# Convolution taps: two loads of 16 rows and 32-row transposes in place of one load of 31 rows and 31-row transposes

### What is the reference?

```python
CONV_E, CONV_WIDTH = 2048, 31

def _depthwise_causal_conv(y, w, b):            # w: a_dw_w, 31 x 2048
    out = lax.conv_general_dilated(
        y, w.reshape(CONV_WIDTH, 1, e).astype(y.dtype),
        window_strides=(1,), padding=[(CONV_WIDTH - 1, 0)],
        dimension_numbers=("NWC", "WIO", "NWC"), feature_group_count=e)
    return out + b.astype(y.dtype)

def _conformer_layer(x, norm_g, w_in, dw_w, dw_b, ln_g, ln_b, w_out):
    h = _rms_norm(x, norm_g)
    u = h @ w_in                                # w_in: 2048 x 6144
    a, b, z = jnp.split(u, 3, axis=-1)
    y = a * jax.nn.sigmoid(b)
    y = _depthwise_causal_conv(y, dw_w, dw_b)
    y = jax.nn.silu(_layer_norm(y, ln_g, ln_b))
    y = y * jax.nn.silu(z)
    return x + y @ w_out
...
```

### What was edited?

The taps come in two loads of 16 rows each, rows 0 to 15 of the weight into partitions 0 to 15 and rows 15 to 30 into partitions 16 to 31, so that row 15 is there twice. There are then fifteen small loads, and the last of them (the positions) goes behind unit 12. Each of the 16 transposes takes 32 rows, and ScalarE copies the columns 0 to 15 and 17 to 31 of each block in two instructions.

```diff
+N_SMALL = 15
 SMALL_AT, TABLES_AT = 5, 13
...
-                yield junk[0:TAPS, 0:D], t["a_dw_w"][0, :, :]
+                yield junk[0:KT, 0:D], t["a_dw_w"][0, 0:KT, :]
+                yield junk[KT:2 * KT, 0:D], t["a_dw_w"][0, TAPS - KT:TAPS, :]
                 yield lam_rows, t["b_lambda"].rearrange("o a d -> o (a d)").to_broadcast([P, 4 * DH])
                 yield pos_rows_i, t["positions_2"][0, :].rearrange("(t p) -> t p", p=P)
...
-                if 0 <= u - SMALL_AT < 7:
+                if 0 <= u - SMALL_AT < 8:
                     for dst, src in small[2 * (u - SMALL_AT):2 * (u - SMALL_AT) + 2]:
                         load_rows(dst, src)
...
-                    nc.scalar.activation(taps.rearrange("p a b -> p (a b)"), PS[:, 7, 0:KT * TAPS], ACT.Copy)\
+                    both = PS[:, 7, :].rearrange("p (k n) -> p k n", k=KT)
+                    nc.scalar.activation(taps[:, :, 0:KT], both[:, :, 0:KT], ACT.Copy)
+                    nc.scalar.activation(taps[:, :, KT:TAPS], both[:, :, 2 * KT + KT - TAPS:2 * KT], ACT.Copy)\
                         .then_inc(S["tables_ready"], 1)
...
-                    pe.wait_ge(S["rows_loaded"], 16 * 14)
+                    pe.wait_ge(S["rows_loaded"], 16 * N_SMALL)
...
-                        ins = T.transpose(PS[:, 7, k * TAPS:(k + 1) * TAPS], junk[0:TAPS, k * P:(k + 1) * P],
-                                          ident[0:TAPS, 0:TAPS])
+                        ins = T.transpose(PS[:, 7, k * 32:(k + 1) * 32], junk[0:32, k * P:(k + 1) * P],
+                                          ident[0:32, 0:32])
...
```

More of the change, by code:

```diff
@@ L342, in _ @@
                              .rearrange("k p n -> p k n")).then_inc(S[f"w{u % RAW}_loaded"], 16)
-                if 0 <= u - SMALL_AT < 7:
+                if 0 <= u - SMALL_AT < 8:
                     for dst, src in small[2 * (u - SMALL_AT):2 * (u - SMALL_AT) + 2]:
                         load_rows(dst, src)
-                    assert u != SMALL_AT + 6 or n_rows[0] == 16 * 14
+                    assert u != SMALL_AT + 7 or n_rows[0] == 16 * N_SMALL
                 if u == FIRST[C_SG]:
@@ L921, in lambda_and_angles @@
                 dve.wait_ge(S["consts_ready"], 2)
-                dve.wait_ge(S["rows_loaded"], 16 * 14)
+                dve.wait_ge(S["rows_loaded"], 16 * N_SMALL)
                 lam = lam_rows.rearrange("p (i j d) -> p i j d", i=2, j=2)
```

### Where does the old version spend its time?

The page is one execution under the profiler, slowest core; times in us unless marked ns, Lnnn a source line. Parts: engine busy times, 40 slices in busy tenths (PEclk is TensorE's granted clock), DMA queues, the critical chain, the costliest instruction groups (busy, mean ns, idle before and its releaser), DMA issues.

```text
span 1328.6 us, 16011 instructions
## 1 busy us (share of the span) xinstructions
PE 1308.2 (98%) x5887; PEld 1033.9 (78%) x5887; DVE 839.5 (63%) x1309; ACT 773.8 (58%) x1288; POOL 6.1 (0%) x51
## 2 busy tenths in 40 slices
PE   8999999999999999999999999999999999999996
PEld 7765555567888888888888887889888888888885
DVE  5689999987655665445576675555744445566544
ACT  5577788866546554444456665446754445666542
POOL 1000000000000000000000000000000000000000
PEclk9999999999999999999999999999999999999999
DMA  7545445554655656665544445565645556654553
GB/s 259 156 158 167 150 158 160 172 186 157 196 190 177 189 187 187 195 190 190 177 156 143 144 153 174 180 190 156 185 151 159 158 158 176 189 169 148 185 194 111
DMA packets 119571, 228.62 MB, mean 172 GB/s; under 512 B 7213, under 2 KB 11945, under 8 KB 119337
## 3 DMA queue, kind: packets, MB, share of 16 engines
q1 hardware_dynamic: 119464, 227.62, 54.8%
q10 hardware_dynamic: 32, 0.01, 0.0%
HBM read 225.50 MB, written 2.10 MB: 171 GB/s over the span
## 4 chain that ended last, share of the span: by engine, by line
PE 92%; ACT 3%; DVE 2%; DMA 2%; issue 1%; SPq 0%; DVEq 0%; ACTq 0%
PE PS L1367 24%; PE PS L1369 24%; PE PS L1368 24%; PE PS L1355 11%; PE PS L1288 3%; DMA w_raw<-in_a_w_in 2%; PE PS L1302 2%; ACT w_hi L420 1%; ACT L403 1%; DVE w_lo L861 1%; DVE heads_out L1183 1%; ACT work L660 0%; ACT stage L473 0%; DVE aux L1260 0%; PE PS L1298 0%
## 5 line engine op out<-in xcount | busy, mean ns | idle before, releaser
L861 DVE TENSOR_TENSOR w_lo<-w_raw,w_hi 128x1024 fp32r<-128x1024 f32 (+2 forms) x385 | 465.1, 1210 | 412.5 <-ACT w_hi L420 411.0
L420 ACT ACTIVATE w_hi<-w_raw 128x1024 fp32r<-128x1024 f32 (+2 forms) x385 | 402.4, 1047 | 409.3 <-PE PS L1369 376.6
L1367 PE MATMUL PS<-w_hi,actA_hi 128*128 128x512 f32 (+1 forms) x772 | 311.5, 403 | 4.1 <-DVE w_lo L861 2.9
L1367 PE MATMUL PS<-w_hi,actB_hi 128*128 128x512 f32 (+1 forms) x768 | 304.9, 397 | 0.0
L1369 PE MATMUL PS<-w_hi,actA_lo 128*128 128x512 f32 (+1 forms) x772 | 300.0, 389 | 0.0
L1368 PE MATMUL PS<-w_lo,actA_hi 128*128 128x512 f32 (+1 forms) x772 | 299.3, 388 | 0.0
L1369 PE MATMUL PS<-w_hi,actB_lo 128*128 128x512 f32 (+1 forms) x768 | 297.3, 387 | 0.0
L1368 PE MATMUL PS<-w_lo,actB_hi 128*128 128x512 f32 (+1 forms) x768 | 296.5, 386 | 0.0
L1367 PEld LDWEIGHTS PS<-w_hi,actA_hi 128*128 128x128 f32 x772 | 145.4, 188 | 38.5 <-issue 9.0
L1368 PEld LDWEIGHTS PS<-w_lo,actA_hi 128*128 128x128 f32 x772 | 145.5, 189 | 32.6 <-issue 5.0
L1369 PEld LDWEIGHTS PS<-w_hi,actA_lo 128*128 128x128 f32 x772 | 145.3, 188 | 29.8
(11 more groups left out here) (218 smaller groups left out, 714.8 us busy)
## 6 DMA issues: line engine op xcount, KB each, us to landing
w_raw<-in_a_w_in SPq DMA_DIRECT2D x96, 512.0 KB, 4.5
w_raw<-in_w_in SPq DMA_DIRECT2D x88, 512.0 KB, 3.7
w_raw<-in_w_kv SPq DMA_DIRECT2D x64, 512.0 KB, 3.7
w_raw<-in_b_w_in SPq DMA_DIRECT2D x64, 512.0 KB, 3.7
w_raw<-in_a_w_out SPq DMA_DIRECT2D x32, 512.0 KB, 4.0
w_raw<-in_b_w_out SPq DMA_DIRECT2D x32, 512.0 KB, 3.6
w_raw<-in_w_out SPq DMA_DIRECT2D x32, 512.0 KB, 4.2
w_raw<-in_w_q_up SPq DMA_DIRECT2D x8, 384.0 KB, 3.9
```

The source lines that it names most:

```text
L420: nc.scalar.activation(w_hi[:, n % PARTS, 0:2 * w], w_raw[:, u % RAW, 0:2 * w], ACT.Copy)\
L861: V.tensor_tensor(w_lo[:, n % PARTS, 0:2 * w], w_raw[:, u % RAW, 0:2 * w], w_hi[:, n % PARTS, 0:2 * w].bitcast(F32), ALU.subtract)\
L1367: T.matmul(bank, ah, wh[:, kk, :], start=first and kk == 0, stop=False)
```

### How long did it take before?

| | |
|---|---|
| time, median of 3 runs | 1330.77 us (1329.36 to 1331.96) |
| the profiled execution's own time | 1331.18 us |
| its span in the trace | 1328.6 us |
| TensorE busy | 1308.2 us, 98% of the span |
| VectorE busy | 839.5 us, 63% |
| ScalarE busy | 773.8 us, 58% |
| chain that ended last | TensorE 92%, ScalarE 3%, VectorE 2%, DMA 2% |
| mean granted TensorE clock | 0.996 |

### What was expected?

TensorE, busy 98% of the span, was taken to set the time nearly everywhere; 2.95 us of idle time plus 1.7 us of lower clock gave 4.6 us, so 1326.2 us, range 1324.8 to 1328.4.

### What happened to the run time?

The edit hardly moved the run time (-0.37%).

The changed kernel took 1326.18 us (median of 7 runs, 1325.58 to 1326.82) against 1331.08 us of the kernel before beside it (7 runs, 1329.36 to 1332.81). The ratio is 0.9963, with a 95% interval of 0.9951 to 0.9974: faster by 0.26 to 0.49%, 4.9 us at the medians. The profiled execution went from a span of 1328.6 to 1323.8 us, 4.8 us less.

A forecast was written before the change was run, and what follows sets the result against it.

The forecast's parts named there:

- The load on one engine: DMA, about 41 to 46 us: 31-row taps load on one engine, about 10 us for 248 KB, units 11 to 13 queued behind.
- The hole: TensorE's idle time before unit 11's first matmul at 45.52 us: 3.18 less a pitch of 0.23, 2.95 us given back.
- The lower clock: Twelve matmuls behind the idle time, 45.52 to 49.91 us: 4.39 us instead of 2.7 at a lower granted clock, 1.7 us.
- The sum and what could swallow it: Gain of 4.6 us in all; TensorE is full behind 50 us, so little can swallow it.
- What was expected to be small: 32-row transposes and one more ScalarE copy: a tenth or two, on engines with slack; later positions still have some 10 us.
- The strongest objection: A 16-row load also stays on one engine, 256 KB queue, unit 11 as late or 0.5 us later: 1331.0 us.

### Why was the prediction right?

**The main cause.** The 31 rows of taps went to the chip as a load that one DMA engine carried alone, and the weights of the next units (a unit is 512 KB of weights, twelve matmuls of TensorE) queued behind it on that engine. With the whole change in place but the taps loaded as 31 rows and 1 row, the kernel took 1331.29 us, the time of the kernel before (ratio 0.9998, 0.9989 to 1.0007). With the kernel before changed only in the loads, cut into 30 rows and 1 row, and the load of the positions one unit later, it took 1326.5 us, the time of the changed kernel. With 29 rows and 2 rows in their place it took 1330.63. So the number of rows in a load decides; two loads instead of one, the 32-row transposes and the later positions do not make the gain.

**What sets the engines of a load.** 31, 29 and 23 rows held the weights up (13.3 to 13.6, 12.7 and 10.8 us for the slowest load of weights from issue to landing), 30 and 16 rows did not (5.2 and 6.2 us). The Trainium skill, in "DMA: Bandwidth & Descriptors", section "Why a DMA increments its semaphore by 16 and not by 1", states that a load runs on the largest number of engines up to 16 that divides the slowest dimension of both its source and its destination: by that rule one engine for 31, 29 and 23 rows, 15 for 30 and 16 for 16. The runs agree: behind 31 rows the profile shows one engine alone at 26 GB/s and 6.8% of sixteen, and the 31 rows took 12.7 us, while 30 rows took 3.2 us at 77 GB/s, more than one engine moves. That it was fifteen engines was not counted.

**The load on one engine.** The prediction read the stretch at 20 to 31 GB/s from 41 to 46 us as one engine with the units' shares queued on it, and gave the 248 KB of taps about 10 us on it. The engine was read rightly. The taps took longer, 12.7 us, and were over at 41.3 us; what moves alone from there to 46.2 us is what had queued behind them.

**The hole.** The prediction took 2.95 us of idle TensorE at unit 11, from 42.34 to 45.52 us less one matmul's pitch. It is gone: in the changed kernel the same two matmuls start at 42.25 and 42.48, and ScalarE splits the unit at 37.48 instead of 43.05 us. This step held.

**The lower clock.** The prediction took another 1.7 us, from twelve matmuls that lasted 4.39 us instead of 2.7 behind the hole. The granted clock was 0.51, close to TensorE's lower level of 1.2 GHz, from 45.4 to 48.8 us, right behind some 3 us of idle time, which costs 0.49 x 3.4 = 1.7 us; in the changed kernel it is 1.00 there and the twelve matmuls take 2.72 us (42.48 to 45.20). This step held as well, but less surely than it was put. That an idle stretch brings the lower clock is not the same each time: with the taps in loads of 29 and 2 rows a hole of 1.7 us was followed by 3.4 us at 1.00, and one of 1.4 us later by a stretch at 0.55.

**The sum and what could swallow it.** 4.6 us were forecast, 4.9 measured at the medians, with an interval of 3.5 to 6.5 us by the ratio. The two traces put 4.7 us of it between 25 and 50 us: unit 12 starts at 45.20 instead of 49.91. The spans differ by 4.8 us, so nearly nothing was given back or won later, as was expected from a TensorE that is busy nearly all the way behind 50 us. That the time itself came out within 0.1 us of the forecast is luck: the median of the kernel before moved by 0.3 us between its 3 runs on record and the 7 beside the result.

**What was expected to be small.** The prediction gave the larger transposes and the second copy a tenth or two, on engines with slack. TensorE, which makes the transposes, has none there, but they cost nothing: 32 rows take a median of 222 ns against 221 for 31 rows. The two copies take 0.39 us each instead of 0.58 for one, and ScalarE waits for TensorE again behind them. The positions, now loaded behind unit 12, are issued at 31.84 us and VectorE casts them to float at 47.69, without a wait of TensorE.

**The strongest objection, that 16 rows also stay on one engine,** would have left 20 to 31 GB/s around 43 us; the changed kernel moves 72 to 420 GB/s from 40 to 48 us. It did not come true. Its price of 1331.0 us took all 256 KB to queue ahead of unit 11; but the second load of 16 rows is issued behind unit 11's weights, at 30.40 against 29.96 us, so only half of them would have stood ahead of that unit. What time that gives was not measured.

**What the prediction left out.** It reckoned with one place where late weights end, the first matmul of their unit. They also push back VectorE's work, and behind that stands the cast of the positions, for which the transposes ahead of unit 13 wait. In the kernel before TensorE came to those transposes later itself (52.76 us, the cast at 52.41), so the wait did not show. With the taps in loads of 23 and 8 rows it was what remained: no hole at unit 11, 1.4 us at unit 13, then a stretch at 0.53 of the clock, and 1329.11 us.

### What carries over to other kernels?

Look at the row counts of small loads that share a queue with the stream that feeds the bottleneck: here a load of 31 rows cost 4.9 us by delaying the weights behind it, though no engine was seen waiting for the taps themselves, and moving one row into a load of its own (30 and 1) gave it all back. In a profile the sign is a long, low and steady stretch in the DMA row (20 to 31 GB/s here, one sixteenth busy) with a weight load that lands many microseconds late. Price an idle stretch of TensorE with the slower matmuls behind it where the trace shows them, and follow late data to the end of the queue of every engine that it delays, not only to its first reader.

### What did the runs show that was not expected?

The lower clock does not follow each hole: behind a hole of 2.4 us (loads of 31 and 1 rows) and one of 1.4 us (23 and 8) it came, behind one of 1.7 us (29 and 2) it stayed at 1.00 for 3.4 us. Nor does it always come at once: behind the hole of 2.4 us TensorE first worked for 0.9 us at 1.00. When it came, the granted clock was 0.51 to 0.55 over 3.4 us, 1.5 to 1.7 us lost, more than the hole itself where that was 1.4 us. What decides was not settled.

And shortening the load on one engine by a quarter, from 31 rows to 23, won only 2.4 us (1331.47 us, the median of 27 runs of the kernel before taken beside it, to 1329.11), although the weights then came in time for their own matmuls; cutting it to 30 rows won 5.0 (to 1326.5).
